# Order of the last heads' norms, their root, and the layer norm's affine part at the end of a gated recurrence

### Which function is being tuned?

```python
def c_layer(x, ...):
    q, zf, zb, i, g = split_cols(modulate(x, shift, scale) @ w_in, widths)
    ...
    o_f, oc_f = hgrn2_direction(q, i, zf, lb_f, ..., reverse=False)
    o_b, oc_b = hgrn2_direction(q, i, zb, lb_b, ..., reverse=True)
    y = hgrn2_readout(o_f + o_b, g, g_norm, w_out)
    return layer_norm(DEEPNORM_ALPHA * x + gate * y, ln_g, ln_b)

def hgrn2_readout(o, g, g_norm, w_out):
    on = o * lax.rsqrt(jnp.mean(o * o, axis=-1, keepdims=True) + RMS_EPS) * g_norm
    return (on.transpose(0, 2, 1, 3).reshape(B, L, H * dv) * jax.nn.silu(g)) @ w_out

def layer_norm(x, g, b):
    mu = x.mean(-1, keepdims=True)
    var = jnp.square(x - mu).mean(-1, keepdims=True)
    return (x - mu) * lax.rsqrt(var + LN_EPS) * g + b
```

### Which lines change?

In pass 8 the norm of head 6 moves: on ScalarE its squares and root go behind the two exponentials of the level factors; on VectorE its scaling goes behind the low parts of heads 4 and 5, and its gating behind the first two masks of head 7; on TensorE its turn goes behind the first two level products. Head 7's root becomes a square root on ScalarE and a reciprocal on VectorE, in place of a logarithm and an exponential. In the layer norm, the second half's root is issued ahead of the first half's affine part, and VectorE takes the affine part of the last 3 of 8 column tiles of the second half.

```diff
--- before.py
+++ after.py
@@ -1411,6 +1411,9 @@
 
 
             OUT, GATHERED = UC["c_out"], 4
+            BY_SCALAR = 5
             halves = [slice(0, LC), slice(LC, L)]
 
             def out_place(which, n):
@@ -1585,6 +1588,8 @@
                     def scale(h):
 
                         dve.wait_ge(S.head_root, h + 1)
+                        if h == CH - 1:
+                            link(nc.vector.reciprocal(ssq[:, 2, h, :], ssq[:, 2, h, :]))
                         if h:
                             dve.wait_ge(S.head_turned, h)
                         nc.vector.tensor_tensor(scaled_o.rearrange("p (n c) -> p n c", n=NB),
@@ -1609,7 +1614,7 @@
                         h = t - 1
                         if 0 <= h < CH:
                             queries(h)
-                        if t >= 2:
+                        if t >= 2 and t != CH:
                             scale(t - 2)
                         if 0 <= h < CH:
                             keys(h)
@@ -1618,16 +1623,18 @@
                                     y_low(k, S.operand)
                             states(h)
                             weigh(h)
-                        if t >= 2:
+                        if t >= 2 and t != CH:
                             gate(t - 2)
-                        if h == CH - 1:
+                        if t == CH:
                             y_low(4, S.operand)
                             y_low(5, S.operand)
+                            scale(CH - 2)
                         for dr in range(2):
                             if 0 <= h < CH:
                                 masks(h, 2 * dr)
                                 masks(h, 2 * dr + 1)
-                                if h == CH - 1 and dr == 0:
+                                if t == CH and dr == 0:
+                                    gate(CH - 2)
                                     y_low(6, S.operand)
                             if t < CH and dr == 0:
                                 decays(t, 0)
@@ -1708,6 +1715,10 @@
                     norms(0)
                     inverse(1)
                     norms(1)
+                    for k in range(BY_SCALAR, KT):
+                        x = X[:, k, halves[1]]
+                        dve.wait_ge(S.res_next, KT + k + 1)
+                        nc.vector.tensor_scalar(x, x, vec1("ln_g1", k), vec1("ln_b1", k), O.mult, O.add)
 
                 @block.scalar
                 def _(act):
@@ -1796,6 +1807,12 @@
                             last = nc.scalar.activation(scaled_o[:, n * P:(n + 1) * P], PS[:, 7, n * P:(n + 1) * P],
                                                         A.Square, accum_out=ssq[:, 0, h, n:n + 1])
                         link(last)
+                        if h == CH - 1:
+                            nc.scalar.activation(ssq[:, 2, h, :], ssq[:, 0, h, :], A.Sqrt, bias=const("eps")[:, 1:2],
+                                                 scale=KSCALE * KSCALE / P).then_inc(S.head_root, 1)
+                            return
                         link(nc.scalar.activation(ssq[:, 1, h, :], ssq[:, 0, h, :], A.Ln, bias=const("eps")[:, 1:2],
                                                   scale=KSCALE * KSCALE / P))
                         nc.scalar.activation(ssq[:, 2, h, :], ssq[:, 1, h, :], A.Exp, scale=-0.5).then_inc(S.head_root, 1)
@@ -1839,8 +1856,8 @@
                         nc.scalar.activation(ln_root[:, halves[s]], PS[:, s, 0:LC], A.Sqrt, bias=const("eps")[:, 0:1],
                                              scale=1.0 / D).then_inc(S.layer_root, 1)
 
-                    def ln_affine(s):
-                        for k in range(KT):
+                    def ln_affine(s, n):
+                        for k in range(n):
                             act.wait_ge(S.res_next, KT * s + k + 1)
                             nc.scalar.activation(X[:, k, halves[s]], X[:, k, halves[s]], A.Identity,
                                                  bias=vec1("ln_b1", k), scale=vec1("ln_g1", k))
@@ -1861,6 +1878,10 @@
                             nc.scalar.activation(buf_z, buf_z, A.Exp).then_inc(S.exp_z, 1)
                             act.wait_ge(S.levels_y, h + 1)
                             nc.scalar.activation(buf_y, buf_y, A.Exp).then_inc(S.exp_y, 1)
+                        if t == CH:
+                            root(CH - 2)
                         if tiles:
                             empty(tiles[0])
                             empty(tiles[1])
@@ -1887,9 +1908,9 @@
                     ln_square(0)
                     ln_rooted(0)
                     ln_square(1)
-                    ln_affine(0)
                     ln_rooted(1)
-                    ln_affine(1)
+                    ln_affine(0, KT)
+                    ln_affine(1, BY_SCALAR)
 
                 @block.tensor
                 def _(pe):
@@ -2057,11 +2078,11 @@
                             tile(tiles[0])
                         if scans:
                             own_states(h)
-                        if t >= 2:
+                        end = t == CH
+                        if t >= 2 and not end:
                             turn(t - 2)
                         if tiles:
                             tile(tiles[1])
-                        end = t == CH
                         if end:
                             gather_steps(14)
                         if scans:
@@ -2070,6 +2091,7 @@
                         if tiles:
                             tile(tiles[2])
                         if end:
+                            turn(CH - 2)
                             gather_steps(2)
                         if scans:
                             chunk(h, 0)
```

### What did one profiled run look like?

The page is one execution under the profiler, slowest core; times in us unless marked ns, Lnnn a source line. Parts: engine busy times, 40 slices in busy tenths (PEclk is TensorE's granted clock), DMA queues, the critical chain, the costliest instruction groups (busy, mean ns, idle before and its releaser), DMA issues. The chain is left out here.

```text
span 2440.6 us, 36142 instructions
## 1 busy us (share of the span) xinstructions
PE 2269.5 (93%) x15278; PEld 1871.9 (77%) x15278; DVE 1473.6 (60%) x2260; ACT 1089.1 (45%) x1735; POOL 206.5 (8%) x104
## 2 busy tenths in 40 slices
PE   7999889789999987898899999999998899999998
PEld 5888667578888876686587888886786687888886
DVE  2133583739787796547667666347467577666356
ACT  3211472557557673336634334244246534334243
POOL 0000101523223240101000000000101000000000
PEclk8999999899999999999999999999999999999999
DMA  9111005211111112230122222231320022222321
GB/s 369 53 69 52 35 2 224 104 44 62 53 45 61 44 62 93 86 139 19 44 73 87 86 104 91 108 121 55 118 104 18 19 70 87 104 89 101 111 105 52
DMA packets 35201, 205.19 MB, mean 84 GB/s; under 512 B 3936, under 2 KB 5472, under 8 KB 14816
## 3 DMA queue, kind: packets, MB, share of 16 engines
q1 hardware_dynamic: 35040, 202.88, 23.1%
HBM read 200.77 MB, written 2.10 MB: 83 GB/s over the span
## 5 line engine op out<-in xcount | busy, mean ns | idle before, releaser
L300 PE MATMUL ps<-a_high,w_high 128*128 128x512 f32 (+1 forms) x1680 | 627.1, 373 | 34.0 <-DVE a_low L2610 18.5
L302 PE MATMUL ps<-a_high,w_low 128*128 128x512 f32 (+1 forms) x1680 | 619.5, 369 | 0.0
L301 PE MATMUL ps<-a_low,w_high 128*128 128x512 f32 (+1 forms) x1680 | 619.4, 369 | 0.0
L2228 DVE TENSOR_TENSOR w_low<-raw_ring,w_high 128x2048 fp32r<-128x2048 f32 x102 | 233.9, 2293 | 267.7 <-ACT w_high L2222 263.0
L300 PEld LDWEIGHTS ps<-a_high,w_high 128*128 128x128 f32 x1680 | 318.5, 190 | 97.4 <-DVE w_low L2228 26.2
L301 PEld LDWEIGHTS ps<-a_low,w_high 128*128 128x128 f32 x1680 | 318.8, 190 | 53.5 <-issue 1.4
L302 PEld LDWEIGHTS ps<-a_high,w_low 128*128 128x128 f32 x1680 | 318.4, 189 | 53.0
L2222 ACT ACTIVATE w_high<-raw_ring 128x2048 fp32r<-128x2048 f32 x102 | 195.2, 1914 | 358.8 <-PE ps L302 270.1
L300 PE MATMUL ps<-x_high,place_high 128*128 128x512 f32 (+1 forms) x704 | 251.0, 357 | 15.1 <-POOL place_low L292 7.8
L301 PE MATMUL ps<-x_low,place_high 128*128 128x512 f32 (+1 forms) x704 | 245.2, 348 | 0.0
L302 PE MATMUL ps<-x_high,place_low 128*128 128x512 f32 (+1 forms) x704 | 244.9, 348 | 0.0
(11 more groups left out here) (395 smaller groups left out, 3974.3 us busy)
## 6 DMA issues: line engine op xcount, KB each, us to landing
raw_ring<-w_dram SPq DMA_DIRECT2D x110, 1024.0 KB, 4.9
arena<-w_dram SPq DMA_DIRECT2D x26, 1024.0 KB, 7.6
place_raw<-wc_dram SPq DMA_DIRECT2D x48, 512.0 KB, 3.5
place_raw<-w_dram SPq DMA_DIRECT2D x11, 1024.0 KB, 4.9
ab_raw<-w_dram SPq DMA_DIRECT2D x10, 1024.0 KB, 4.9
x<-xT_dram SPq DMA_DIRECT2D x4, 512.0 KB, 13.9
out_dram<-x SPq DMA_DIRECT2D x1, 2048.0 KB, 7.2
arena<-r_dram SPq DMA_DIRECT2D x2, 992.0 KB, 5.9
```

Of the source, the lines that this page charges most:

```text
L300: nc.tensor.matmul(out, wh, xh, start=start, stop=False)
L301: nc.tensor.matmul(out, wh, xl, start=False, stop=False)
L302: return nc.tensor.matmul(out, wl, xh, start=False, stop=stop)
L2228: nc.vector.tensor_tensor(self.low(n), self.raw(n), self.high(n).bitcast(f32), O.subtract)\
```

### How fast was the old version?

| | us |
|---|---|
| time, median of 3 runs | 2444.2 |
| lowest and highest run | 2442.47, 2444.41 |
| the profiled execution | 2442.42 |
| its span in the profile | 2440.6 |
| busy: TensorE, VectorE, ScalarE | 2269.5, 1473.6, 1089.1 |
| stretch 880 to 980 us: TensorE, VectorE, ScalarE busy | 72.3, 70.4, 54.9 |

### What did the forecast say?

The prediction took some 90 us, where engines wait for each other in a chain, as what the change acts on. Gains of 1.8, 1.0 and 1.4 us sum to 4.2, plus 0.3 for the clock: 2439.5 us, between 2437.3 and 2441.6.

### What happened to the run time?

Run time stayed within half a per cent, down by 0.16%.

The changed kernel takes 2440.39 us (median of 20 runs) against 2444.11 us for the kernel before (median of 20): a ratio of 0.9984, with a 95% interval from 0.9977 to 0.9991. That is 3.9 us, with 2.2 to 5.6 us inside the interval. One run of the kernel before, of 5695.8 us, was a slow one and stands outside the ratio. The profiled execution took 2438.05 us.

A forecast was written before the change was run, and what follows sets the result against it.

The forecast's parts named there:

- three terms: Gains forecast for moving head 6's norm (1.8 us), head 7's root (1.0 us) and the layer norm (1.4 us).
- Head 6's norm moved: 1.8 us forecast: Pass 8: copies come about 2.9 us sooner, VectorE drops 1.5 to 2.1 us of wait and scaling; 1.8 us taken.
- I see no new wait: Head 6's moved turn, scaling and gating fall where TensorE has gathers to do, adding no wait; behind the 1.8 us.
- Head 7's root: 1.0 us forecast: Scaling comes 1.3 us earlier, but TensorE has gathers until 0.96 us before its turn; worth 1.0 us.
- The 0.3 us allowed for the clock: Shorter TensorE idle stretches may spare some slow products, 0.63 instead of 0.39 us behind the last turn; 0.3 us.
- The layer norm: 1.4 us forecast: Second root can start at 969.2 rather than 970.83; ScalarE's affine tiles end near 976.1 instead of 977.6; 1.4 us.
- The forecast's way to a slower kernel: Gathers behind the idle stretch: 42 products take 0.2 us more each, 8.4 less 4.2 gained, 2448 us; slower 0.06.

### Why was the prediction right or wrong?

**The total held, two of its three terms held, and one failed: that it came out so near is in part luck.** Forecast were 2439.5 us, from 2437.3 to 2441.6; measured were 2440.39, 3.9 us less than before by the ratio. The main cause of the gain is head 7's root and the layer norm: with these alone changed the kernel took 0.9987 of the time before (0.9978 to 0.9996), 3.2 us less, and its stretch from head 7's gate to the next layer was 2.5 us shorter than in the first profile of the kernel before, from which the forecast was read. The luck is that in the profile with the whole change this stretch is only 1.1 us shorter, and 2.7 of the 4.4 us between the two profiled executions lie behind it, where the forecast had no term.

**Head 6's norm moved: 1.8 us forecast, no such gain in the trace.** The forecast was that VectorE, whose level factors release head 7's products, drops a wait and a scaling, and that the moved turn, scaling and gating cost nothing, as TensorE has gathers to do there. The step that failed is "I see no new wait". What came true is the start: head 7's own states started 2.7 us sooner (2.9 forecast), and VectorE reached its query weights 2.15 us sooner (1.5 to 2.1 forecast). But VectorE's pause for head 6's root, and the scaling that reads PSUM behind it, were where GpSimd did its third split of the output weights (the subtraction that makes a low part). With both gone, VectorE had 10 us of subtractions of two SBUF operands without a gap, and that split took 12.6 us instead of 5.5. TensorE waited 2.35 us for it, then ran seven products at 0.63 us and one at 0.59 instead of 0.39; and the fourth split, starting late, held VectorE's query weights for 2.1 us, all that VectorE had gained. Head 7's level products started 24.3 us behind the gate activation, against 22.4 in the profile that the prediction was read from.

The moved turn wasn't free either. It stands between head 7's first level products and what follows, where it takes TensorE 0.4 us: from the start of these products to the first square of head 7's root it is 13.3 us in all four profiles with the norm moved, and 12.9 in all four without.

That the splits are the cause is shown by the whole change with GpSimd's last two splits cut to 16 of 1024 columns: the products started at 20.2 us, 2.2 us sooner than in the first profile before, TensorE's wait and VectorE's delay were gone, and the kernel took 0.9970 of the time before (0.9958 to 0.9982). How much of the 2.2 us is the move's own no run shows, as the splits weren't cut in the kernel before. There one VectorE subtraction behind the third split took 1.05 us instead of 0.41; without these 0.64 us some 1.5 us are left, an estimate. With only the gathers reordered, so that the late tiles come last, TensorE's wait went and the products started at 22.4 us; VectorE's delay remained.

The Trainium skill's page "SBUF — State Buffer" says in "Who interferes with whom" that a VectorE instruction with two SBUF inputs contends with a GpSimd instruction that reads SBUF, and in "SBUF: two separate sides" that the one that starts first gets the shared ports for its whole length and "the other fully blocks". The traces agree: 0.41 us became 2.59 for VectorE where GpSimd was first, in the second profile of the kernel before, and 16 columns took GpSimd 0.34 or 5.83 us with the splits cut short.

**The row it was read from was one outcome of a contest.** In a third profile of the code before, with extra work added later, the products started at 24.6 us instead of 22.4, since GpSimd's fourth split got in between two of VectorE's subtractions. In the second, of the kernel unchanged, the same happened and TensorE also ran seven gather products at 0.63 us behind an idle 1.94 us: 26.0. With only the root and the layer norm changed they started at 22.9. With the norm moved, and the splits and gathers left as they were, they started at 24.3 twice. So the move costs 1.9 us against the first profile and 0.3 against the mean of the four, 24.0; either way it doesn't bring 1.8. The whole stretch says the same: without the 2 us of added work in the third it is 92.3, 95.9 and 93.8 us in the three profiles of the code before, 94.0 in the mean, against 94.3 with the norm moved alone and 91.2 with the whole change. The times don't settle it: the norm moved alone gave a ratio of 0.9991 (0.9981 to 1.0000), 2.2 us less with 0 to 4.6 inside the interval, so that the term failed is read from the profiles and not from the time.

**Head 7's root: 1.0 us forecast, 1.2 measured.** From its first square to the low part of the output it took 6.08 us instead of 7.26. The load and the exponential went, the reciprocal took the 0.18 us that was estimated at 0.2, and the turn came right behind the last gathers, as forecast. The 0.3 us allowed for the clock came in this pair of profiles: the products behind the turn ran at 0.40 us instead of 0.63, and the next step was 0.66 us sooner. With the gathers reordered it was 0.1 us, and the products ran at 0.63 there.

The Trainium skill's page "ScalarE: Activation LUTs" counts one table load for a logarithm followed by an exponential ("Table sets: the hidden batching unit"); the trace before shows two, of 1.28 us each, and it is one of these that the square root saves. The layer norm's own load, at 953.7 us before, is gone too, which gains nothing: ScalarE then still waited 2.43 us for TensorE.

**The layer norm: 1.4 us forecast, 1.2 measured.** From the centring of the second half to the next layer's first split it took 14.22 us instead of 15.44, the second root 1.5 us sooner. Another 0.35 us fell away ahead of it, at the last tile's join: VectorE waits 0.59 us there in the four profiles with this part changed and 0.94 or 0.95 in the others. Why is open.

**The forecast's way to a slower kernel, all 42 gather products at the lower clock, was met in part:** eight of the 42 ran slow, which is some 1.6 us (eight times 0.2) and not 8.4, and behind a wait that the forecast didn't have.

**What stays open.** The 2.7 us behind the stretch are two drops of TensorE's clock, near 1311 and 1997 us, that the changed kernel's profile lacks, of 1.66 us each, less 0.6 us that it loses elsewhere. All three drops, the third near 2038, stand in the four profiles with head 6's norm in its old place and in the one with short splits; of the three with the norm moved and full splits, two have none and one has one. A kernel before with its next layer begun 2 us later kept all three and took 1.0003 of the time (0.9992 to 1.0014), so a later start alone isn't shown to be the reason. Nor is the moment itself: the next layer began at 979.5 us with only the root and the layer norm changed, with all three drops, and at 979.8 with only the norm moved, with none. Whether the change removes them in most executions isn't settled. The three profiles with fewer drops are of executions with a granted clock of 0.977, as high as any run of these kernels; the mean of the runs is 0.975 with the whole change and with the norm alone, 0.974 with the gathers reordered, and 0.973 in the 29 runs of the kernel before beside them. That also takes weight from the profile of the reordered gathers, which were timed at 0.9992 (0.9983 to 1.0001) although their stretch is 1.3 us shorter there than the whole change's: it is of their fastest run. And ahead of the stretch, where the programs are alike, the profiles differ too: head 7's gate activation starts between 883.9 and 889.7 us.

### What carries over to other kernels?

A pause of one engine may be another's turn: before closing a gap on VectorE, look at which GpSimd instructions lie across it, how long they take elsewhere, and what VectorE reads next (PSUM or two SBUF operands). An instruction whose duration differs five times between equal instances is probably waiting inside it, as the split of 16 columns did here, and no wait row shows that. An instruction that is moved off one chain still takes its time on another, as the turn did. And where two engines contend, one profile is one outcome; a second profile of the unchanged kernel is worth more than a finer reading of the first.

### What did the runs show of the hardware that was not expected?

- The winner of the contest between VectorE and GpSimd differs between executions of the same code: a waiting GpSimd subtraction of 1024 columns was once let in after 0.3 us, between two VectorE subtractions issued back to back (2.64 us in all), and once waited 5 us through the same row of them (7.44 us in all).
- The kernel before, unchanged, varied by 3.6 us over a stretch of some 92 us (92.28 and 95.92), without any difference in the program.
- A drop of TensorE to 1.2 GHz (products of 0.63 us instead of 0.39) stood at the same three pieces of work in five of eight profiles and cost 1.66 us where two profiles could be laid beside each other. The same idle wait ahead of it, 2.8 us, was followed by a drop in one profile and by none in another.
